# One weight stream through three stages: shared weight, operand and ring buffers in a decoder step on one Trainium2 core

### What is the reference?

```python
def mixer_layer(h, ...):
    xn = rms_norm(h, norm_g)
    z = xn @ w_in                       # 2048 -> 89 tiles of 128 columns
    ...                                 # token shift, wkv7 recurrence per head
    ya = (y * jax.nn.silu(g_r)) @ w_proj_a
    vn = layer_norm(vg, sgu_ln_g, sgu_ln_b)
    s = chunk_spatial_mix(vn, sgu_w, sgu_b)
    yb = (u * s * jax.nn.silu(g_g)) @ w_proj_b
    m = jax.nn.sigmoid(gate_a) * ya + jax.nn.sigmoid(gate_b) * yb
    return h + m @ w_out, new_shift, S, vn
# and a final rms_norm
```

### Which lines change?

Weight buffers (raw, high, rest), operand buffers of one 384-column piece, the ring, the RMS factor and the norm weights live in one object for all three stages. The weights are numbered through: 33 of the front, 168 of the mix stage, 96 of the tail; the loads, high parts and rests run two to four tiles ahead of the products, also across a stage's end. The front's pieces become 384, 384 and 320 without padding; its first piece lies in the shared operand buffer and serves as the mix stage's first piece, so that stage no longer loads, scales and splits it, nor stores and loads the RMS factor. The last tile of the mix stage renews the operand for the tail's first piece, while its own products run. The barriers between the stages stay. In the front the operand ring grows from 3 to 6 buffers, the first weight tile is loaded, copied and subtracted in four quarters, and ScalarE instead of VectorE makes the high parts of later tiles.

```diff
-NCH = 364
-TP = 3 * NCH
+TP = TOK
+PIECES = ((0, 384), (384, 384), (768, 320))
+N_MIX = NFRONT + NPIECE * len(STREAM)
...
+class Shared:
+    def __init__(self, nc, sc, a, yT, sT):
+        ...
+        self.raw, self.wh, self.wl = two("w_raw", F32), two("w_hi", F32R), two("w_lo", F32R)
+        self.xh, self.xl = sc.sb("x_hi", [P, KT, PW], F32R), sc.sb("x_lo", [P, KT, PW], F32R)
+        self.ring_sb = sc.sb("x_ring", [P, 4 * PW])
+        self.rstd, self.g_sb = sc.sb("rstd", [P, TP]), sc.sb("norm_g_sb", [P, KT])
+    def weights(self, sp, n):
+        s = n % 2
+        ...
+        after(sp, self.lo_ready, n - 2)
+        if n < N_MIX:
+            tile = n if n < NFRONT else STREAM[(n - NFRONT) % len(STREAM)]
+            sp.dma_start(self.raw[s][:, :], self.w_in[tile]).then_inc(self.w_loaded[s], 16)
+        ...
+    def high(self, act, n):
+        s = n % 2
+        act.wait_ge(self.w_loaded[s], 16 * ((n + 1) // 2))
+        after(act, self.group_done, n - 1)
+        self.nc.scalar.activation(self.wh[s][:, :], self.raw[s][:, :], ACT.Copy).then_inc(self.hi_ready, 1)
+    def low(self, dve, n):
+        s = n % 2
+        dve.wait_ge(self.hi_ready, n)
+        dve.tensor_tensor(self.wl[s][:, :], self.raw[s][:, :], self.wh[s][:, :].bitcast(F32), SUB).then_inc(self.lo_ready, 1)
+    def load_x(self, sp, q, k):
+        i, (at, w) = (q - 1) * KT + k, PIECES[q % NPIECE]
+        src = self.xT[k] if q < NPIECE else self.yT[k] if k < KH else self.sT[k - KH]
+        after(sp, self.x_ready, i - 3)
+        sp.dma_start(self.ring[k % 4][:, 0:w], src[:, at:at + w]).then_inc(self.x_loaded[k % 4], 16)
+    def x_high(self, act, q, k): ...
+        act.wait_ge(self.x_used, i + 1)
+    def x_low(self, dve, q, k): ...
+        if k == KT - 1:
+            dve.wait_ge(self.group_done, NFRONT + q * len(STREAM))
...
 front, SyncE
-        ring = [aux[:, :], rstd[:, :], stage[0][:, ZO:ZW]]
+        ring = [aux[:, :], rstd[:, :], stage[0][:, ZO:ZW], extra[0][:, :], extra[1][:, :], sh.ring_sb[:, 0:TP]]
...
+                    if n == 1:
+                        for j in range(4):
+                            sp.dma_start(sh.raw[0][:, quarter(j)], sh.w_in[0][:, quarter(j)]).then_inc(first_loaded[j], 16)
+                    if n == 4:
+                        sh.weights(sp, 1)
                     if n >= R:
                         sp.wait_ge(sq_added, n - R + 1)
-                    if n in (1, 3):
-                        gm.load(sp, n // 2, 0, n // 2)
...
-                for g in range(2, NFRONT):
-                    gm.load(sp, g, g // 2, g % 2)
-                sp.wait_ge(rstd_ready, 1)
-                sp.dma_start(rstd_dram, rstd[:, :]).then_inc(extra_stored, 16)
+                for g in range(2, NFRONT + 3):
+                    sh.weights(sp, g)
 front, TensorE
+                def products(s, k):
+                    for w, x0, x12 in ((sh.wh, sh.xh, xh2), (sh.wh, sh.xl, xl2), (sh.wl, sh.xh, xh2)):
+                        for c, (at, n) in enumerate(PIECES):
+                            moving = x12[:, k, at - PW:at - PW + n] if c else x0[:, k, :]
+                            mm = pe.matmul(acc[s][:, c, 0:n], w[s][:, k * P:(k + 1) * P], moving, ...)
 front, ScalarE and VectorE, after the first two tiles
+                    if g >= 2:
+                        sh.high(act, g + 2)
...
-                    if 0 < g and g + 2 < NFRONT:
-                        gm.split(dve, g // 2 + 1, g % 2)
+                    if g:
+                        sh.low(dve, g + 2)
 mix stage
     def renews(self, u):
-        return u % self.nt == self.nt - 1 and u // self.nt + 1 < len(self.PIECES)
+        return u % self.nt == self.nt - 1
+    def first_x(self, sp, q):
+        if q == NPIECE:
+            sp.wait_ge(self.y_stored, 16 * NHALF * (PW // CH))
+            for s in range(2):
+                sp.wait_ge(self.stored[s], 16 * self.stores(self.nt + s))
+        for k in range(4):
+            self.sh.load_x(sp, q, k)
...
-                gm.sync_start(sp, a["norm_g"], rstd_dram, first_load)
+                sp.wait_ge(filled, POOL_FILLS)
+                s_load(sp, 0)
+                gm.load_sgu(sp)
+                sh.weights(sp, NFRONT + 3)
...
-                gm.scalar_start(act)
...
-                gm.vector_start(dve)
 tail
-                weights(0)
...
-                    if u + 1 < NU:
-                        weights(u + 1)
+                    if 4 <= u + 1 < NU:
+                        sh.weights(sp, N_MIX + u + 1)
...
-                for n in range(KT):
-                    x_high(0, n)
-                    if n + 4 < KT:
-                        feed(0, n + 4)
-                    if n == 3:
-                        high(0)
-                    if n == KT - 4:
-                        high(1)
```

More of the change, by code:

```diff
@@ L40 @@
 NFRONT = T_U
+GATED = [T_GG + n // 2 if n % 2 == 0 else T_U + n // 2 for n in range(2 * KH)]
+STREAM = [*range(T_VG, T_VG + KH), *range(T_GA, T_GA + KH), *GATED, *range(T_GA + KH, NTILE)]
+N_MIX = NFRONT + NPIECE * len(STREAM)
 TABLES = {"ident": P, "avg": P, "ones": P, "mask": 3 * CH, "sample_mask": 3 * CH, "reset": HP * CH, "sample_reset": HP * CH,
@@ L103, in clear @@
         self.nc.all_engine_barrier()
[L106 to L166, removed]
@@ L178, in phase_front @@
+def phase_front(nc, sh, norm_g, mu, shiftT, z, shift_out):
     with ExitStack() as stack:
         sc = Scope(nc, stack)
-        xh = sc.sb("fr_xh", [P, KT, TP], F32R)
-        xl = sc.sb("fr_xl", [P, KT, TP], F32R)
-        gm = Gemm(nc, sc, "fr", wt, KT, xh, xl, (0, 0))
+        REST = TP - PW
+        xh2, xl2 = sc.sb("fr_xh", [P, KT, REST], F32R), sc.sb("fr_xl", [P, KT, REST], F32R)
+        acc = [sc.ps(f"fr_acc{s}", [P, NPIECE, 512]) for s in range(2)]
         stage = [sc.sb(f"fr_stage{s}", [P, ZW]) for s in range(2)]
@@ L184, in phase_front @@
         ssq = stage[1][:, ZO:ZW]
[L185 to L189, removed]
+        eps, ones = sc.sb("fr_eps", [P, 1]), sc.sb("fr_ones", [P, P])
+        rstd, aux, g_sb = sh.rstd, sc.sb("fr_aux", [P, TP]), sh.g_sb
+        extra = [sc.sb(f"fr_x{n}", [P, TP]) for n in range(2)]
         mu_sb, zprev = sc.sb("fr_mu", [P, N_SHIFT]), sc.sb("fr_zprev", [P, N_SHIFT, BATCH])
@@ L236, in _, with first_high @@
                 pool.memset(stage[1][:, 0:ZO], 0.0).then_inc(const_ready, 1)
-                for b in ring:
-                    pool.memset(b[:, TOK:TP], 0.0).then_inc(const_ready, 1)
             @block.scalar
             def _(act):
-                act.wait_ge(const_ready, 4 + R)
+                act.wait_ge(const_ready, 4)
                 def square(n):
-                    act.wait_ge(gm.x_ready, n + 1)
+                    act.wait_ge(x_ready, n + 1)
                     nc.scalar.activation(x(n), x(n), ACT.Square).then_inc(sq_ready, 1)
+                def first_high(j):
+                    act.wait_ge(first_loaded[j], 16)
+                    nc.scalar.activation(sh.wh[0][:, quarter(j)], sh.raw[0][:, quarter(j)], ACT.Copy).then_inc(first_hi, 1)
                 act.wait_ge(g_loaded, 16)
@@ L249, in _ @@
                     act.wait_ge(x_loaded[n % R], 16 * (n // R + 1))
[L250 to L254, removed]
+                    scale = g_sb[:, n:n + 1]
+                    nc.scalar.activation(sh.xh[:, n, :], x(n)[:, 0:PW], ACT.Copy, scale=scale)
+                    nc.scalar.activation(xh2[:, n, :], x(n)[:, PW:TP], ACT.Copy, scale=scale).then_inc(xh_ready, 1)
+                    if n < 4:
+                        first_high(n)
+                    if n == 4:
+                        act.wait_ge(sh.w_loaded[1], 16)
+                        nc.scalar.activation(sh.wh[1][:, :], sh.raw[1][:, :], ACT.Copy).then_inc(sh.hi_ready, 1)
                     if n:
@@ L259, in raw_sums @@
                 def raw_sums(s):
-                    act.wait_ge(gm.group_done[s], 1)
-                    nc.scalar.activation(pieces(stage[s][:, ZO:ZW]), gm.sums(s), ACT.Copy).then_inc(gm.evacuated[s], 1)
+                    act.wait_ge(sh.group_done, s + 1)
+                    zs = stage[s][:, ZO:ZW]
+                    nc.scalar.activation(early(zs), acc[s][:, 0:2, 0:PW], ACT.Copy)
+                    nc.scalar.activation(late(zs), acc[s][:, 2, 0:TP - 2 * PW], ACT.Copy).then_inc(evacuated, 1)
                 act.wait_ge(sq_added, KT)
@@ L268, in _ @@
                 raw_sums(1)
+                act.wait_ge(sh.lo_ready, 2)
+                sh.high(act, 3)
                 for g in range(NFRONT):
-                    i, s = g // 2, g % 2
+                    s = g % 2
+                    if g >= 2:
+                        sh.high(act, g + 2)
                     if g >= T_GR:
-                        act.wait_ge(gm.evacuated[s], i + 1)
+                        act.wait_ge(evacuated, g + 1)
                         after(act, out_ready, g)
@@ L303, in _ @@
                 add(KT - 1)
-                gm.split(dve, 1, 0)
+                dve.wait_ge(sh.w_loaded[0], 16)
```

(107 more changed lines are left out.)

273 lines of the change are left out of this document (116 added, 157 removed).

### Where does the old version spend its time?

How to read it: one execution, slowest core, us unless ns; L and a number is a source line. 1 busy time by engine, 2 the same in 40 slices (tenths; PEclk the granted TensorE clock), 3 DMA queues, 4 the chain that set the end, 5 groups by cost and what they waited for, 6 DMA issues and landing times. The chain is left out here.

```text
span 3514.6 us, 60543 instructions
## 1 busy us (share of the span) xinstructions
PE 3372.9 (96%) x25568; PEld 3281.8 (93%) x25568; DVE 1796.4 (51%) x2212; ACT 1202.1 (34%) x1421; POOL 839.3 (24%) x1465
## 2 busy tenths in 40 slices
PE   7999999996999999999999999999996999999998
PEld 6999999996999999899999989999986899999997
DVE  6333233223666655566665556766633545554654
ACT  5000000002355444545444445554522433433432
POOL 0000000000334343443443444434510003003012
PEclk9999999998999999999999999999988999999999
DMA  4221121114443444544444444544534554565564
GB/s 163 81 74 60 70 74 59 71 58 147 139 133 115 131 141 135 157 123 137 131 124 136 143 144 132 153 137 134 172 103 148 163 180 166 182 197 172 193 206 135
DMA packets 328257, 467.35 MB, mean 133 GB/s; under 512 B 218930, under 2 KB 276786, under 8 KB 296116
## 3 DMA queue, kind: packets, MB, share of 16 engines
q1 hardware_dynamic: 315748, 434.80, 39.7%
q10 hardware_dynamic: 12240, 28.68, 2.1%
HBM read 398.99 MB, written 64.42 MB: 132 GB/s over the span
## 5 line engine op out<-in xcount | busy, mean ns | idle before, releaser
L809 PE MATMUL st_acc<-st_xh,st_wh 128*128 128x384 f32 (+1 forms) x2688 | 914.4, 340 | 34.6 <-DVE st_wl L639 26.0
L809 PE MATMUL st_acc<-st_xh,st_wl 128*128 128x384 f32 (+1 forms) x2688 | 882.3, 328 | 0.0
L809 PE MATMUL st_acc<-st_xl,st_wh 128*128 128x384 f32 (+1 forms) x2688 | 882.3, 328 | 0.0
L809 PEld LDWEIGHTS st_acc<-st_xh,st_wh 128*128 128x128 f32 x2688 | 510.6, 190 | 45.4 <-issue 23.9
L639 DVE TENSOR_TENSOR st_wl<-st_raw,st_wh 128x2048 fp32r<-128x2048 f32 x168 | 394.6, 2349 | 237.6 <-ACT st_wh L546 237.5
L809 PEld LDWEIGHTS st_acc<-st_xh,st_wl 128*128 128x128 f32 x2688 | 511.0, 190 | 2.7
L809 PEld LDWEIGHTS st_acc<-st_xl,st_wh 128*128 128x128 f32 x2688 | 510.0, 190 | 0.0
L546 ACT ACTIVATE st_wh<-st_raw 128x2048 fp32r<-128x2048 f32 x168 | 321.4, 1913 | 389.8 <-PE st_acc L809 384.8
L148 PE MATMUL fr_acc<-fr_xh,fr_wh 128*128 128x364 f32 x1488 | 328.7, 329 | 0.0
L148 PE MATMUL fr_acc<-fr_xl,fr_wh 128*128 128x364 f32 x1488 | 328.0, 328 | 0.0
L148 PE MATMUL fr_acc<-fr_xh,fr_wl 128*128 128x364 f32 x1488 | 327.9, 328 | 0.0
(11 more groups left out here) (233 smaller groups left out, 5147.3 us busy)
## 6 DMA issues: line engine op xcount, KB each, us to landing
st_raw<-in_w_in SPq DMA_DIRECT2D x168, 1024.0 KB, 5.2
tl_raw<-in_w_proj SPq DMA_DIRECT2D x48, 1024.0 KB, 5.0
tl_raw<-in_w_out SPq DMA_DIRECT2D x48, 1024.0 KB, 4.9
fr_raw<-in_w_in SPq DMA_DIRECT2D x33, 1024.0 KB, 4.8
z<-fr_stage ACTq DMA_DIRECT2D x33, 548.0 KB, 2.7
z<-st_stage SPq DMA_DIRECT2D x64, 192.0 KB, 5.6
tl_gate<-z SPq DMA_DIRECT2D x64, 192.0 KB, 2.5
zrk<-z SPq DMA_DIRECT2D x68, 128.0 KB, 5.3
```

Source lines behind the costliest of these rows:

```text
L809: mm = pe.matmul(self.acc[s][:, w], wt[s][:, k * P:(k + 1) * P], x[:, k, w], start=(k == 0 and wt is self.wh and x is self.xh), stop=(k == ...
```

### How fast was the old version?

| | us |
|---|---|
| three runs: median (lowest, highest) | 3523.84 (3521.97, 3524.28) |
| the profiled execution: its time | 3516.33 |
| the profiled execution: its span in the trace | 3514.6 |
| TensorE busy in the span | 3372.9 (96%) |
| VectorE busy | 1796.4 (51%) |
| ScalarE busy | 1202.1 (34%) |
| GpSimd busy | 839.3 (24%) |

### Did it help?

Run time went down by 1.4%.

The changed kernel takes 3472.57 us (median of 3464.4 to 3478.86), the kernel before 3523.3 us beside it: ratio 0.9857, 95% interval 0.9844 to 0.9869, which is 50.7 us less. The profiled execution took 3464.4 us. The changed kernel's four executions lie two and two some 10 us apart (3464.4 and 3468.71; 3476.44 and 3478.86), and the profiled one is of the lower two.

What follows compares the result with a forecast made beforehand. The prediction took TensorE, busy 96% of the span, to bound the kernel. Savings of 12, 9, 18 and 21 us sum to 60: 3524 - 60 = 3464 us, 8 times in 10 between 3448 and 3484.

Steps and rivals of the forecast that it cites:

- Start: Kernel start: six ring buffers and a quartered first tile remove waits for loads, except first load and split; 12 us saved.
- Front to mix: Front's end: weights and operand ready behind the barrier save 14 us, operand feed and first recurrence step about 4; 18 saved.
- Mix to tail: Mix stage's end: waits for weights (21.3 us) and operand (6.5) go, with part of the slow clock; 21 us saved.
- strongest way to no gain: Stage ends: last-tile renewal, first recurrence step and ScalarE's high parts only move waits behind barriers; 3520 us, within 0.2%: 0.02.
- Pieces: Front's matmuls: a triple of 384, 384, 320 takes 0.4944 us against 0.4998; over 1584 triples 9 us saved.

### Why was the prediction right in sum, and wrong in two of its terms?

**Main cause.** The kernel became 50.7 us faster (3523.3 to 3472.57 us) because TensorE, which is busy 97% of the span, waits less for loads and splits at the start and hardly at all for them behind the first stage end: 13.5 and 23.6 us of the 51.9 us between the two profiled executions. The deeper ring at the start (six buffers for three), and operand and weights ready behind the barrier between front and mix stage, are what did it: taken back singly, the deeper ring costs 12.8 us by the trace and the ready operand 12.8 us, each 13 us of the whole time.

**The sum.** The forecast added four savings, 12 us at the start, 9 from the pieces, 18 from front to mix stage and 21 from mix stage to tail, to 60 us and 3464 us. It was 9 too high against the median; the range of 3448 to 3484 held. That the profiled execution took 3464.4 us is luck: it lies 51.9 us, not 60, below the profiled execution before (3516.33). And the sum came out near partly by luck: a term 14 us too large stood beside one 6 us too small, and the term of the pieces was met without its reason.

**Start, 12 us forecast, 13.5 measured.** The forecast gave it to six ring buffers and a first weight tile in quarters, which take away waits for loads. The ring is shown, the quarters are not: with three ring buffers again and the quarters kept the third weight tile starts at 80.65 instead of 67.81 us, and TensorE's waits for operand blocks go from 4.1 back to 12.5 us. The first load and split stayed, as forecast: 10.3 us of wait beside 12.0 before. What the quarters add to a ring of six was not run.

**Front to mix, 18 us forecast, 23.6 measured.** The forecast took 14 us of the first wait and some 4 of the operand's feed and of a wait in the recurrence. The mechanism was right; the size was low. The barrier and the last store stayed (8.2 us idle), so the first wait went from 21.4 to 8.2, that is 13.2 for the 14 of the forecast. The 4 us were the mis-sized part: 10.4 us. The recurrence step's wait fell from 5.3 to 0.7 us, 1.6 us of waits for operand blocks went, and the rest, about 4 us, goes with TensorE's clock, 0.95 of full speed instead of 0.81 in the 32 us after the first product (32 x 0.14 = 4.5 by the means, an estimate). Operand and weights share the whole: 12.8 us is lost when only the operand is loaded again behind the barrier, so 10.8 is left for the weights, by subtraction.

**Mix to tail, 21 us forecast, 6.6 measured.** This is the step that failed. The forecast took the 21.3 us wait for weights, the 6.5 us for operand blocks and part of the slow clock as gone, less what the barrier must wait for the last operand block; with 21 us saved it left some 7 us of waiting there (21.3 + 6.5 - 21), or a little more for the clock. The waits went, and most of the slow clock after them (0.95 for 0.76). But TensorE now idles 26.6 us ahead of the first tail product: against 27.8 us of waits before only 1.2 are saved, and the other 5.4 of the 6.6 go with the clock. The mis-sized step is the barrier's delay: it opened 5.0 us behind the mix stage's last product before and 26.4 behind it after. About 14 us of this is the renewal: the sixteen operand blocks go through four ring buffers, the fifth to eighth loads were issued only 1.3 us before the last product's end, and the last block is split 14.6 us past it. With that renewal put back behind the barrier the opening comes 14 us earlier, and the whole hand-over is only 4.4 us longer: the renewal is a trade, worth a fifth of the forecast. Another 5.7 us is an order that the forecast did not look at: VectorE made the last readout only after the operand blocks, and SyncE waited for a weight tile's split and issued a 1 MB weight load just ahead of the last stores, on the same queue. Those 128 KB stores landed 5.2 us after issue instead of 1.9, and the barrier waits for them. With readout and stores moved ahead of that load the hand-over fell from 162.6 to 156.9 us. The forecast's strongest way to no gain, 3520 us with waits that only move behind the barriers, thus happened at this stage end in the mirrored form: they moved ahead of the barrier. From front to mix stage and at the start the waits went for good.

The Trainium skill, page "DMA: Bandwidth & Descriptors", section "Queues, rings and completion order", says that each DMA engine consumes a queue's descriptors in ring order. The traces agree: the stores took 5.2 us to land behind the 1 MB load, 1.9 before the change and 2.5 with the load behind them.

**Pieces, 9 us forecast, 9.5 in the profiled execution.** The number agrees by luck: the reason given, the sizes of the pieces, doesn't hold by itself. The forecast added the paces of tail matmuls of 384 and 320 columns to 0.4944 us for a triple in the front, where three of 364 took 0.4998. With the pieces alone put into the kernel before, a triple took 0.500 us and the whole 1.0003 times as long (0.9995 to 1.0012), no gain. The changed front ran at 0.4935 us a triple in both traces of the changed kernel and at 0.500 in that of a kernel with an identical front (only its tail's operand was loaded later), throughout the front and at full clock in both. So it seems that part of the changed kernel's executions have this term and the others have none of it, which would put them about 10 us apart, as they are (3464 to 3469, 3476 to 3479 us). This is not shown: no execution of the upper group was traced, and the kernel before, at 0.500 in its own trace and in those of its four variants, spreads over 10 us too, some 7 of which can come from the mix stage (1732.3 and 1739.5 us with the same code). What in the changed front makes the shorter pace possible stays open: the pieces without the products' waits for operand blocks, with the operand in two tensors, and with the high parts made by ScalarE, all gave 0.500, though on a chip where the changed front was never run. Untried are these parts together and the pace's dependence on how the front starts.

### What carries over to other kernels?

Where work is moved across a barrier, add up both sides: what it delays ahead of the opening, and what it saves behind it. A stage's last readout and its last stores come before any prefetch on the same engine and queue, since the stores must have landed when the barrier opens and the prefetch need only be issued (5.7 us of the hand-over here for a change of order). But the issue itself waits for the split that frees its buffer, and with the new order that set the opening. A pace read from one stage's matmuls is not yet the pace of another stage with the same sizes; a kernel with that one edit alone costs little to try and would have shown it.

### What did the runs show of the hardware?

- One front, instruction for instruction, ran its triples of 384, 384 and 320 columns at 0.4935 us in two traces of the changed kernel and at 0.5000 in that of a kernel altered only behind it, at full granted clock, uniformly through the 734 or 744 us; what decides is open; in the tail the same sizes took 133.36/768 = 0.1737 and 105.86/720 = 0.1470 us a matmul, 0.4944 for the three.
- In the kernel before, pieces of 364 x 3 and of 384, 384, 320 take the same 0.500 us a triple, though the second has 4 columns less (1088 for 1092).
- The hand-over through the barrier itself is short: with the stores out of its way it opened 2.1 us after the last split ended, at 2677.3 us.
- One stage with one code differs between executions: from the recurrence's first product to its last product the mix stage took 1732.3 us in the trace of the kernel before and 1739.5 in that of the same kernel with other pieces in the front.
